# Value differences by shifted row copies instead of column differences and a second set of transposes, in a pooling and stick-breaking attention layer with experts

## What was changed

`v_st` moves to the room of `wo_hi`. When the tile of new rows is staged, and again when all nine are, SP copies the staged rows from SBUF to SBUF into `dv`, shifted by one partition, so that each row of `dv` holds the row before; the first partition of each tile comes from the last of the tile ahead, that of tile PT from a cached row, that of tile 0 is zero. VectorE then subtracts `v_st` tile by tile. The second set of transposes, its copies, the column differences, `edge` and `vprev` go away. The v stores stand behind the copies on SP, and the output weights no longer wait for the stores' landing; the casts wh wait for the stores and for all nine differences, and begin at u = 13 instead of 12. The rows of gains and shifts wait for `turn_v`, not for `turn_dv`. The pool pieces PM:2 to PM:11 move to other units. Outside block B the transposes of blocks A and C take fp32r operands (the identity `plus` instead of `ident`), with `plus` made at the start.

```diff
@@ PE_BESIDE (ACT_BESIDE alike, with the steps wh:0 to wh:7 at 13 to 20)
-    1: "TV:0", 3: "PM:0", 4: "PM:1", 5: "TV:1", 7: "TV:2", 9: "TV:3", 10: "TV:4", 12: "TV:5", 14: "TV:6", 15: "TV:7",
-    16: "TV:8", 17: "PM:2", 18: "PM:3", 19: "PM:4", 20: "PM:5", 21: "PM:6", 22: "PM:7", 23: "PM:8", 24: "PM:9",
-    25: "PM:10", 26: "PM:11", 28: "M0:0", ...
+    3: "PM:0", 4: "PM:1", 5: "PM:2", 6: "PM:3", 8: "PM:4", 11: "PM:5", 15: "PM:6",
+    17: "PM:7", 19: "PM:8", 21: "PM:9", 23: "PM:10", 25: "PM:11", 28: "M0:0", ...
@@ DVE_BESIDE
-    3: "DV:0", 16: "wl:0", ...
+    1: "DV:0", 5: "DV:1", 6: "DV:2", 7: "DV:3", 8: "DV:4", 9: "DV:5", 10: "DV:6", 11: "DV:7", 12: "DV:8", 16: "wl:0", ...
@@ block B, rooms and SP
-        v_st = raw_flat[:, 3 * D:3 * D + TILES * 512].rearrange("p (t c) -> p t c", c=512)
+        v_st = hi_flat[:, D:D + TILES * 512].rearrange("p (t c) -> p t c", c=512)
+        BEFORE = ((0, 1), (1, TILES))
...
+            sp.dma_start(dv[0:1, PT, :], flat_v[PAST - 1:PAST, :]).then_inc(before_in[0], 16)
...
+            def rows_before(n):
+                lo, hi = BEFORE[group_of(n)]
+                if n < hi - 1:
+                    return
+                done = before_in[group_of(n)]
+                if n == 0:
+                    sp.dma_start(dv[1:DEC, PT, :], v_st[0:DEC - 1, PT, :]).then_inc(done, 16)
+                    return
+                ts = slice(lo - 1, hi - 1)
+                sp.dma_start(dv[1:EVEN + 1, ts, :], v_st[0:EVEN, ts, :]).then_inc(done, 16)
+                sp.dma_start(dv[EVEN + 1:P, ts, :], v_st[EVEN:P - 1, ts, :]).then_inc(done, 16)
+                first = max(lo - 1, 1)
+                sp.dma_start(dv[0:1, first:hi - 1, :], v_st[P - 1:P, first - 1:hi - 2, :]).then_inc(done, 16)
+            for n in range(TILES):
+                sp.wait_ge(*v_staged(n))
+                rows_before(n)
             sp.wait_ge(side_loaded, CACHE_LOADS)
             for n, t in enumerate(ORDER):
-                sp.wait_ge(*v_staged(n))
                 sp.dma_start(vo.rearrange("t h d -> t (h d)"), v_st[0:rows(t), t, :]).then_inc(state_stored, 16)
             sp.wait_ge(old_ready, 1)
-            sp.wait_ge(state_stored, EARLY_STORES)
             for half in range(2):
                 sp.dma_start(wo_raw[:, 4 * half:4 * half + 4, :], ...)
-            sp.wait_ge(dv_turned, TILES)
+            sp.wait_ge(v_turned, TILES)
@@ block B, PE, ACT, DVE
-                    pe.wait_ge(dv_copied, ORDER.index(i) + 1)
+                    pe.wait_ge(dv_ready, ORDER.index(i) + 1)
...
                 act.wait_ge(state_stored, EARLY_STORES)
+                act.wait_ge(dv_ready, TILES)
                 act.activation(wo_hi[:, k, :], wo_raw[:, k, :], ACT.Copy).then_inc(wo_hi_ready, 1)
...
-            def differences(lo, hi):
-                then(dve.tensor_tensor(vT[:, :, lo + 1:hi][:, :, ::-1], vT[:, :, lo:hi - 1][:, :, ::-1],
-                                       vT[:, :, lo + 1:hi][:, :, ::-1], ALU.subtract))
+            def differences(n):
+                j = ORDER[n]
+                r, g = rows(j), group_of(n)
+                dve.wait_ge(before_in[g], 16 * (2 if g == 0 else 3))
+                dve.tensor_tensor(dv[0:r, j, :], dv[0:r, j, :], v_st[0:r, j, :], ALU.subtract).then_inc(dv_ready, 1)
@@ block A and block C, transposes (block A shown)
-                    mm = pe.transpose(banks[:, k // 4, (k % 4) * P:(k % 4) * P + r],
-                                      src[0:r, k * P:(k + 1) * P], ident[0:r, 0:r])
+                    mm = pe.transpose(banks[:, k // 4, (k % 4) * P:(k % 4) * P + r].bitcast(F32R),
+                                      src[0:r, k * P:(k + 1) * P], plus[0:r, 0:r])
```

More of the change, by code:

```diff
@@ L570, in _ @@
         def _(act):
+            act.wait_ge(const_ready, IDENT)
+            act.activation(plus[:, :], ident[:, :], ACT.Copy)
             act.wait_ge(const_ready, MODB)
@@ L650, in _ @@
                 evict(m)
-                if m == 4:
-                    act.activation(plus[:, :], ident[:, :], ACT.Copy)
         @block.vector
@@ L1022, in v_bank, with group_of @@
             return 4 + (n + 2) % 4
+        def group_of(n):
+            return next(g for g, (lo, hi) in enumerate(BEFORE) if lo <= n < hi)
         def v_staged(n):
@@ L1189, in pool_map @@
                 pe.matmul(out[:, 0:w], wp[:, g, :], proj[:, g, t0:t0 + w], start=True, stop=True).then_inc(pool_mixed, 1)
-            def turn_dv(n):
-                j = ORDER[n]
-                r = rows(j)
-                pe.wait_ge(dv_ready, 2 if n else 1)
-                out = take("TV", n, (dv_copied, n + 1))
-                for f in range(4):
-                    mm = flip(out[0:r, f * P:(f + 1) * P], vT_bits[:, f, j * P:j * P + r])
-                mm.then_inc(dv_turned, 1)
             def scores(u):
@@ L1339, in _ @@
                         pool_map(n)
-                    elif step == "TV":
-                        turn_dv(n)
                     elif step in ("M0", "M1"):
@@ L1675, in block_b, with block_c @@
         return hn2_of(TILES - 1), by_chunk(sh2)
-def block_c(nc, over, we_rooms, ident, plus, mhalf, psum, proj, old_room, wgr, blog, blog_last, gather, rs_hn2, last_hn2, last_shift,
+def block_c(nc, over, we_rooms, ident, plus, mhalf, psum, proj, proj_bits, old_room, wgr, blog, blog_last, gather, rs_hn2, last_hn2, last_shift,
             logits, fixed, mod_d, x1_d, hn2_d, ff_d, w_up, w_down, ln2_g, ln2_b, k_prompt, k_sample, y_prompt, y_sample):
@@ L2380, in turn_k @@
                 for f in range(4):
-                    mm = pe.transpose(psum[0:rows(t), K_BANKS[t], f * P:(f + 1) * P], proj[:, 8 + f, t * P:t * P + rows(t)], ident[:, :])
+                    mm = pe.transpose(psum[0:rows(t), K_BANKS[t], f * P:(f + 1) * P].bitcast(F32R),
+                                      proj_bits[:, 8 + f, t * P:t * P + rows(t)], plus[:, :])
                 mm.then_inc(k_turned, 1)
```

52 lines of the change are left out of this document (19 added, 33 removed), and 10 rows, old and new, of tables (ACT_BESIDE, DVE_BESIDE, PE_BESIDE).

## The program it belongs to

```python
def _stick_breaking(q, k, v, q_pos, k_pos):
    ...
        z = jnp.einsum('bqhd,bkhd->bhqk', qi, k).astype(jnp.float32) * scale
        valid = (k_pos[None, :] < pi[:, None])[None, None]
        log_beta = jax.nn.log_sigmoid(z)
        log_1m = jnp.where(valid, jax.nn.log_sigmoid(-z), 0.0)
        suffix = lax.cumsum(log_1m, axis=3, reverse=True) - log_1m
        a = jnp.where(valid, jnp.exp(log_beta + suffix), 0.0)
        return jnp.einsum('bhqk,bkhd->bqhd', a.astype(v.dtype), v)
    ...
    proj = hn @ w_in
    u, q, k, v = jnp.split(proj, [POOL_WIDTH, POOL_WIDTH + SB_WIDTH, POOL_WIDTH + 2 * SB_WIDTH], axis=-1)
    pool_out, new_pool = _pool_mixer(u, hist_pool, past, w_pool, pool_scale)
    ...
    mix = jnp.concatenate([pool_out, attn], axis=-1) @ w_out
    x = _layer_norm(ALPHA * x + (1 + g1) * mix, ln1_g, ln1_b)
    ...
    ff = _moe(hn2, w_group, b_group, w_router, b_router, w_up, w_down)
```

## The kernel as it stood

| | us |
|---|---|
| median of 3 runs (824.43 to 832.34) | 828.92 |
| the profiled execution, its own time | 828.35 |
| its span, first to last instruction | 826.6 |
| PE busy | 786.3 (95%) |
| DVE busy | 570.4 (69%) |
| ACT busy | 369.9 (45%) |

### One profiled run, no edit

The page is one execution under the profiler, slowest core; times in us unless marked ns, Lnnn a source line. Parts: engine busy times, 40 slices in busy tenths (PEclk is TensorE's granted clock), DMA queues, the critical chain, the costliest instruction groups (busy, mean ns, idle before and its releaser), DMA issues. The chain is left out here.

```text
span 826.6 us, 13533 instructions
## 1 busy us (share of the span) xinstructions
PE 786.3 (95%) x4844; PEld 618.8 (75%) x4845; DVE 570.4 (69%) x653; ACT 369.9 (45%) x679; POOL 310.6 (38%) x261
## 2 busy tenths in 40 slices
PE   7999999999989999998999998699999999999995
PEld 4889999999956555775676787488888888888641
DVE  6769876741064794886768867979556999655178
ACT  4661221221254963444436435654454444444254
POOL 2100899960010030210000020348566788564256
PEclk9999999999995899999999998799999999999997
DMA  9957555630065540421202137967878998889695
GB/s 315 384 169 256 172 174 165 183 101 3 1 212 206 130 138 7 124 76 52 77 26 77 58 122 274 325 234 239 311 272 305 414 409 275 287 295 362 247 379 197
DMA packets 78707, 166.39 MB, mean 201 GB/s; under 512 B 7445, under 2 KB 32581, under 8 KB 76610
## 3 DMA queue, kind: packets, MB, share of 16 engines
q1 hardware_dynamic: 69418, 132.14, 46.1%
q0 software_dynamic: 8048, 29.36, 9.9%
q10 hardware_dynamic: 1192, 4.21, 1.5%
HBM read 132.57 MB, written 33.12 MB: 200 GB/s over the span
## 5 line engine op out<-in xcount | busy, mean ns | idle before, releaser
L2496 PE MATMUL psum<-we_hi,x_parts 128*128 x384 | 138.2, 405 | 0.8 <-ACT x_parts L2253 0.8
L2041 DVE TENSOR_TENSOR we_lo<-we_raw,we_hi 128x2048 fp32r<-128x2048 f32 x48 | 116.9, 2440 | 2.2 <-ACT we_hi L2221 0.7
L484 PE MATMUL psum<-hn_hi,w_hi 128*128 128x364 f32 (+1 forms) x380 | 91.3, 332 | 1.2 <-DVE hn_lo L710 1.1
L484 PE MATMUL psum<-hn_lo,w_hi 128*128 128x364 f32 (+1 forms) x380 | 90.3, 329 | 0.0
L484 PE MATMUL psum<-hn_hi,w_lo 128*128 128x364 f32 (+1 forms) x380 | 90.0, 328 | 0.0
L2040 DVE CAST we_hi<-we_raw 128x2048 fp32r<-128x2048 f32 x44 | 60.4, 1372 | 40.4 <-DMA we_raw<-in_w_up_dram 21.0
L2496 PEld LDWEIGHTS psum<-we_hi,x_parts 128*128 128x128 f32 x384 | 72.7, 189 | 15.6 <-issue 1.1
L1265 PE MATMUL psum<-wo_hi,mixin 128*128 128x512 f32 (+1 forms) x256 | 82.9, 395 | 1.3 <-DVE logits L1636 0.9
L2496 PE MATMUL psum<-we_lo,x_parts 128*128 x192 | 75.8, 395 | 0.0
L787 DVE SCALAR_TENSOR_TENSOR proj<-wm,cT,proj 128x2048 f32<-128x2048 f32 x28 | 73.7, 2679 | 1.5 <-DMA wm<-in_w_mod_dram 1.5
L484 PEld LDWEIGHTS psum<-hn_hi,w_hi 128*128 128x128 f32 x380 | 66.6, 189 | 5.0 <-issue 3.2
(11 more groups left out here) (380 smaller groups left out, 1598.1 us busy)
## 6 DMA issues: line engine op xcount, KB each, us to landing
we_raw<-in_w_up_dram SPq DMA_DIRECT2D x32, 1024.0 KB, 6.5
wm<-in_w_mod_dram SPq DMA_DIRECT2D x16, 1024.0 KB, 5.5
we_raw<-in_w_down_dram SPq DMA_DIRECT2D x16, 1024.0 KB
w_raw<-in_w_in_dram SPq DMA_DIRECT2D x16, 512.0 KB, 6.4
we_raw<-ff_d SPq DMA_DIRECT2D x12, 512.0 KB, 7.3
proj<-in_x_prompt_dram SPq DMA_DIRECT2D x4, 1024.0 KB, 8.0
sc_room<-in_w_mod_dram SPq DMA_DIRECT2D x4, 1024.0 KB, 11.2
wo_raw<-in_w_out_dram SPq DMA_DIRECT2D x2, 2048.0 KB, 11.3
```

The costliest lines, as they stand in the source:

```text
L484: mm = pe.matmul(psum[:, 2 * c + slot, 0:n], w[:, slot, k, :], hn[:, k, t0:t0 + n], start=(k == 0 and w is w_hi and hn is hn_hi), stop=(k ...
L2041: dve.tensor_tensor(we_lo[:, a:b], raw, we_hi[:, a:b].bitcast(F32), ALU.subtract).then_inc(ready, 1)
L2496: mm = pe.matmul(psum[:, bank, :], x[:, s, k, :], w[:, bass.ds(at + k * 2 * DE, 2 * DE)], start=(k == 0 and x is x_hi and w is we_hi), sto ...
```

## Expected

PE bounds projections and experts; attention's start loses to a 1.2 GHz stretch, then VectorE sets the pace to 304 us. 7.3 + 0.7 + 0.5 + 0.4 + 0.3 = 9.2 us off 828.35, plus 0.57: 819.7 us, range 814 to 829.

## On the chip

The kernel now needs 0.65% less time.

The kernel after takes 821.11 us in the median (817.18 to 823.58, 20 executions), the kernel before 825.64 (821.51 to 835.85, 20 executions beside them). The ratio is 0.9935 with a 95% interval of 0.9913 to 0.9957, that is 3.6 to 7.2 us less: a gain, but a smaller one than the 1% that the prediction had set as the least that can be told. Forecast were 819.7 us and 814 to 829. The profiled execution of after took 818.5 us (span 816.7), against 828.35 (826.6) for the one of before: 9.9 us, near the 9.2 of the sum, but twice what the medians differ by. Of 104 executions of the kernel before beside the experiments, 23 took 831 to 836 us at a mean granted clock of 0.957 to 0.962, the rest 820 to 829 at 0.965 to 0.980, and the profile on which the prediction rests lies between them, with 828.35 us and 0.965.

The account below looks back on a forecast made before the run.

Parts of the forecast that it names:

- What the first 16 attention units gain is carried to the end: Attention: VectorE sets the pace from 278 to 304 us, so unit 16's earlier start, 7.3 us net, counts in full.
- mark of 277.13: Start of unit 16's sigmoid in the profile of before, in us; the forecast put it 7.8 us earlier, at 269.3.
- the 7.3 us: Start of attention: unit 16's sigmoid 7.8 us earlier, less 0.5 for ten hand-overs between engines.
- The walk to unit 16: Start of attention, unit by unit at 2.4 GHz: unit 7's scan at 252.3, differences done 263.0, unit 16's sigmoid 269.3.
- the fast end: SBUF-to-SBUF copies at 365 to 418 GB/s, 5.0 to 5.8 us, landing at 247 to 248 us; VectorE's wait nothing.
- a sign of being wrong: Start of attention: VectorE waiting over 2 us for the copies would show the forecast wrong.
- the second sign of being wrong: Start of attention: ScalarE waiting for the output weights ahead of its first cast would show the forecast wrong.
- Unit 25's product: Attention, unit 25: a 64-column product replaces the 512-column one of 1.09 us; 0.7 us gained, between 0 and 1.09.
- The transposes: Outside attention, fp32 to fp32r: projections 0.4 us, router 0.3, expert loop 0.5; 1.2 us together.
- the first rival: Start of attention: the clock falls later, from short pauses of PE in units 8 to 15; 823.3 us, chance 0.25.
- fall as before: Start of attention: clock falls near 249.5 again, PE bounds at 1.2 GHz, 2.1 us gained in all; 826.8 us, chance 0.17.
- The copies late: Start of attention: late landing holds VectorE and unit 7's scan; 841.3 us at 70 GB/s, chance 0.06.

Follow-up runs that it names:

- experiment 2: Two throwaway pool products in PE's 2.16 us wait ahead of the first transposed difference: in before 825.02 us; in before with fp32r transposes outside attention 819.35 us.
- second profile of before: The unchanged kernel before, profiled a second time: median 825.83 us over 12 executions, ratio to before 1.0015.
- experiment 5: After with the large copies issued in two groups, 817.89 us; then also with the differences moved forward into VectorE's waits, 817.65 us.
- second profile of after: The unchanged kernel after, profiled a second time: median 821.21 us, ratio to before 0.992.
- experiment 6: After with the large shifted copies issued behind the nine stores of v instead of ahead of them: 832.01 us, ratio to before 1.0055.

## Looking back

### Why the time was right, and where the reasons were not

**The clock at the start of attention: the mechanism right, its weight wrong.** In the profiled execution the pause of 2.16 us did bring the clock down, and the change takes that pause away; experiment 2 shows the first, on one execution of each kernel, the two profiles and 32 executions of after the second. The step that failed is the first one: *"What the first 16 attention units gain is carried to the end"* counted from a mark of 277.13, read from one execution. In the second profile of before the mark stands at 268.31, and none of its 12 executions lies above 829.3 us. Nor is such a gain carried to the end exactly: of the 8.8 us between these two profiles 4.8 are left in the span. So the 7.3 us are a gain in the executions that have the long stretch; if those are the 23 of 104, which no profile shows, that is an estimated 1.6 us as a mean over all, and in the median it is next to nothing (1.1 us for all of the change but the transposes, interval from 3.9 less to 0.5 more). The prediction put the profiled execution 0.57 us under the median of three; it stood 2.7 over the median of 20.

**The walk to unit 16: right at the end, by errors that cancel.** The mark was 269.09 and 269.55 for 269.3, or 269.8 with the hand-overs. The copies were taken at the fast end (landing 247 to 248, wait nothing); they landed at 250.7, and VectorE waited 1.76 and, in the second profile, 2.61 us, over the 2 that I had named as a sign of being wrong. The first copy, 1.8 MB, took 9.1 us from issue to landing, and in the stretches from 240 to 248 the traffic is 233 to 295 GB/s, not 365 to 418. (The slow stretch at 522 that the prediction set aside as gather traffic has stores of k and loads of expert weights; the gather starts at 527.38 there.) In the first profile the wait cost little, as unit 7's scan could not start before some 252.3 anyway: it stands at 252.26 in experiment 5, where it waits for its sigmoid. In the second it moved that scan to 253.48. Behind the copies the stores and weights came later than the queue's bytes alone said: SP needed 10.01 us to issue the nine stores instead of 5.68, so the weights were there at 262.49 instead of 259.5, and ScalarE waited: the second sign of being wrong. VectorE in turn finished its differences at 262.0 instead of 263.0. From the first cast to the mark the forecast had 6.3 us; it is 5.4 in the second profile of after and 5.5 in experiment 5, both at 1.00, and 6.6 in the first profile, which has the low clock near 264 in between. So the mark came out by luck: in the first profile the low clock made up for what the walk had too long, in the second the cast, 1.1 us later than forecast, did. By experiment 5 the late copies and weights were worth 0.3 us at the mark in the first profile and 1.9 in the second. The Trainium skill ("DMA: Bandwidth & Descriptors", section "Where 436 GB/s comes from") says that transfers between SBUF and SBUF are bound by the fabric at 435 GB/s; no stretch of after with these copies comes near it.

**Unit 25's product: 0.7 forecast, next to nothing found.** From unit 16's sigmoid to the first output projection it is 37.30 and 37.47 us in before, 37.29 and 37.39 in after.

**The transposes: the step that was mis-sized.** I priced instructions, not what waits behind them.
- Projections: 0.4 forecast, 0.4 found (229.90 to 229.52 on the mean of four profiles with fp32 and ten with fp32r).
- Router: 0.3 forecast, 1.7 found. Up to the counts the forecast held: 0.25 us of the 2 that the 32 transposes lose (6.18 to 4.19 us, at 1.2 GHz) reach them. But the sum ended there, at nothing for what follows, and the gather of the first tile behind the counts took 1.6 us less; why it did stayed open.
- First tile of the experts: not in the sum, 0.6 found on the mean, from the profiles in which the clock had come back earlier; it may be chance.
- Loop: 0.5 forecast, 0.8 found, just over the bound of 0.7. A pair lasts 0.29 us now, where near 0.36 was forecast and 0.38 stood before.

Together 3.5 us against 1.2, and 5.1 measured for the edit by itself (1.7 to 8.3); the other 1.6 are found in no stage, and lie within that interval. The Trainium skill ("TensorE: Matmul & The Clock Gate", section "Terms") says that trn2's transpose mode is four times faster for fp32, from which the prediction took that this edit would bring nothing. The runs say otherwise: 271 against 227 ns for one in the loop, and 5.1 us less for the edit by itself.

**The rivals.** The clock did fall later, as the first rival said (near 264 in the first profile, not in the second), for 3.4 us only, which cost some 1.1 us at the mark (experiment 5). It didn't fall as before. The copies late is what experiment 6 made: 7.2 us later gave a mark 13.8 later, nearly twice the price of one for one, since I had left the clock out of it.

So the time came out because errors cancel: 7.3 us were counted for a slow stretch that the usual execution lacks, 2 to 4 too few for the transposes, 4.7 too many in all; and the sum was set off from a median of three, 828.92, that lay 3.3 us over the median of 20. That is luck, not a forecast that held.

### What to carry to other kernels

Profile the kernel before more than once ahead of summing gains against one profile's time, and hold the mean clock of that profile against that of the other executions: a slow stretch that only some executions have is no saving in the others. Follow an edit past the point where your sum ends: of the 2 us saved on 32 transposes 0.25 reached the counts, where the prediction stopped, while the gather behind them took 1.6 us less. Where PE waits for another engine ahead of a stage that it bounds, repeated products in the wait can be cheaper than rebuilding the work: two of them in one wait, with the transposes, made before as fast as after. Compare several profiles before crediting them with a clock that stays up, since it also stays up behind unfilled waits.

### What the runs showed of the hardware that was not expected

- The same program has the clock low for 27 us at one place in one execution and for 3.4 us some 8 us earlier in another; the short stretch ahead made PE late for the wait, and so shortened the pause from 2.16 to 0.60 us.
- A pause of PE is not followed by a fall of its clock each time: behind the waits of 2.25 and 2.11 us in attention the clock is 1.00 in five profiles, and 0.50 behind one or both of them in others, where PE does the same work before and after.
- A copy within SBUF over a single partition keeps the SP queue longest: 1.98 us to issue 14 KB, where 1.8 MB over 112 partitions took 0.61 us.
- In the second profile of before the sigmoids over 768 columns last longer from one to the next, 0.94 us at 268.31, 0.98, 1.01 and 1.05 at 276.27, at equal shapes, while they start 2.4 to 3.0 us apart; what lengthens them stayed open.
